# Attention stage: product with v one step later, gate tiles in halves at every step, first operands loaded during the scans, later ones ten steps ahead

## The edit

The product with v of step t-1 moves into step t, behind the transposes and half a gate tile of step t; each gate tile is made in two halves of 8 matmuls, one in an even and one in the odd step after it. Items are loaded at the seventh step of a head and rotated from the fourth step of the next; before, they were loaded at a head's first step and rotated from its second. The first two items, v and the rotation tables are loaded during the scans, v is reordered by ScalarE there instead of by VectorE after them, the first two score tiles and the transposes of v move ahead among the nine gate tiles that precede the steps, and small parts of the final-state output move with them. The buffers are laid out anew for this; no matmul is added or dropped.

```diff
@@ -618,6 +618,13 @@
...
 
+                if h in (22, 23):
+                    sp_first(e, h - 22)
+                elif h == 24:
+                    sp_v(e)
+                elif h == 30:
+                    sp_rope(e)
+
         def pool_tab(e, h):
...
                     wload(e)
+            pool_hx(e)
 
...
                     act_Y(e, r - 1)
+                if h in (27, 28):
+                    act_v(e, h - 27)
+            act_hx(e)
 
...
             for h in range(NHALF):
+                if h == NHALF - 1:
+                    dve_rope(e, 0, 0)
+                    dve_rope(e, 0, 1)
                 dve_half(e, h)
...
         kT3 = rb.take(2 * NTOK, BF16).rearrange("p (h t) -> p h t", h=2)
+        zsrc = [rb.take(NTOK, BF16) for _ in range(2)]
+        pexs.append(rb.take(640, BF16))
+        osbs = [rb.take(512, BF16)]
+        rb.at = Q2 + 3264
         v3 = rb.take(10 * 256, BF16).rearrange("p (a c) -> p a c", c=256)
-        mask3 = rb.take(8 * 640, BF16).rearrange("p (a n) -> p a n", n=640)
-        ck3 = rb.take(512, BF16).rearrange("p (h t) -> p h t", h=2)
-        cv3 = rb.take(512, BF16).rearrange("p (t c) -> p t c", t=2)
-        osbs = [rb.take(512, BF16) for _ in range(2)]
+        osbs.append(rb.take(512, BF16))
+        zsrc += [rb.take(NTOK, BF16) for _ in range(2)]
+
...
+
+        NPRE = 9
+        preF = []
+        for i in range(NPRE):
+            preF.append(ga_entry(i))
+            if i == 4:
+                hmF = [entry(("hm", x, 0)) for x in range(2)]
+
+
         modC, fillC, otC = {}, {}, {}
-        gi_ = 9
+        gi_ = NPRE
         for t, (h, qt, u, i, n) in enumerate(tiles):
-            if t % 5 == 1:
-                modC[t] = entry(("mod", plan_mod(), 0))
-            if t % 2 == 0 and gi_ < 48:
+            if t % 2 == 0:
+                continue
+            if gi_ < 48:
                 fillC[t] = ga_entry(gi_)
                 gi_ += 1
-            if i == 0 and u:
+            if t % 10 in (3, 7):
+                modC[t] = entry(("mod", plan_mod(), 0))
+            elif i == 1 and u:
                 otC[t] = entry(("ot", u - 1, 0))
...
+        def sp_rope(e):
+
+            e.wait_ge(s_p, 4 * 30)
             e.dma_start(out=ropeC, in_=din["ropeC"]).then_inc(s_rl, 16)
             e.dma_start(out=ropeS, in_=din["ropeS"]).then_inc(s_rl, 16)
-            sp_item(e, 0)
-            sp_item(e, 1)
-            sp_tile(e, "ga", 0, 0, TA0)
-            sp_tile(e, "ga", 0, 1, TA0 + 1)
-            e.wait_ge(s_y, 2 * 16)
-            e.wait_ge(s_ab, 2 * NHALF)
-            e.wait_ge(s_vsel, 1)
+
+        def sp_v(e):
+
+            e.wait_ge(s_y, 2 * 10)
             for kvh in range(2):
                 e.dma_start(out=vraw[kvh], in_=dout["vo"][kvh * 128:(kvh + 1) * 128, :]).then_inc(s_vl, 16)
+
+        def sp_first(e, j):
+
+            if j == 0:
+                for i in range(NST):
+                    e.wait_ge(s_stg[i], 16 * len(range(i, 36, NST)))
+                e.wait_ge(s_p, 4 * 20)
+            sp_item(e, j)
+
+        def sp_C(e):
+            for f in preF[:2]:
+                sp_tile(e, *ents[f], entT[f])
             sp_Y(e, 15)
-            for f in range(2, 9):
+            sp_item(e, 2)
+            sp_item(e, 3)
+            for f in preF[2:]:
                 sp_tile(e, *ents[f], entT[f])
             e.wait_ge(s_yst[0], 16 * 16)
             e.wait_ge(s_yst[1], 16 * 16)
-            e.wait_ge(s_hf, 3)
-            e.dma_start(out=dout["hfin"], in_=hf).then_inc(s_hst, 16)
             zq = [(m, g) for m in range(8) for g in range(8)]
-            nit = 2
+            nit = 4
             for t, (h, qt, u, i, n) in enumerate(tiles):
-                if qt == 0 and h < 7:
-                    for _ in range(2 if h == 2 else 1):
-                        sp_item(e, nit)
-                        nit += 1
+                if t == 4:
+                    e.wait_ge(s_hf, 3)
+                    e.dma_start(out=dout["hfin"], in_=hf).then_inc(s_hst, 16)
+                if nit < len(items) and (qt == 6 or (h == 2 and qt == 9)):
+                    sp_item(e, nit)
+                    nit += 1
                 if t in fillC:
                     f = fillC[t]
                     sp_tile(e, *ents[f], entT[f])
@@ -1069,12 +1108,9 @@
                     sp_z(e, *zq.pop(0))
             assert nit == len(items) and not zq
...
-        def pool_C(e):
-            e.wait_ge(s_y, 2 * 16)
-            e.wait_ge(s_ab, 2 * NHALF)
-            e.dma_start(out=mask3.rearrange("p a n -> p (a n)"), in_=din["mask"]).then_inc(s_cl, 16)
-            e.dma_start(out=ck3.rearrange("p a n -> p (a n)"), in_=din["ckT"]).then_inc(s_cl, 16)
-            e.dma_start(out=cv3.rearrange("p a n -> p (a n)"), in_=din["cv"]).then_inc(s_cl, 16)
+        def pool_hx(e):
+
+            e.wait_ge(s_y, 2 * 10)
...
             e.tensor_tensor(out=fs_, in0=fx, in1=fs_, op=ALU.subtract).then_inc(s_hx, 1)
-            e.wait_ge(s_vcp, 2)
+
+        def pool_C(e):
+
+            e.wait_ge(s_y, 2 * 15)
+            e.dma_start(out=mask3.rearrange("p a n -> p (a n)"), in_=din["mask"]).then_inc(s_cl, 16)
+            e.wait_ge(s_p, 4 * NHALF)
+            e.dma_start(out=ck3.rearrange("p a n -> p (a n)"), in_=din["ckT"]).then_inc(s_cl, 16)
+            e.dma_start(out=cv3.rearrange("p a n -> p (a n)"), in_=din["cv"]).then_inc(s_cl, 16)
             zb = 0
             nb = 0
...
+        def pe_ga(e, f, wv, k0, k1):
+
+            m, ti = ents[f][1:]
+            t0, n = TB[ti]
+            if k0 == 0:
+                pe_entry_free(e, f)
+            for k in range(k0, k1):
+                ins = e.matmul(bank(f % 2)[:, :n], lhsT=wv[:, k, :], rhs=xm3[:, k, t0:t0 + n], start=(k == 0), stop=(k == 15))
+            if k1 == 16:
+                ins.then_inc(s_tile, 1)
+
         def pe_C(e):
             wv = None
-            for f in range(6):
-                m, ti = ga[f]
-                if ti == 0:
+            for i, f in enumerate(preF):
+                if ents[f][2] == 0:
                     wv = wuse(e, 16)
-                pe_entry_free(e, f)
-                pe_tile(e, wv, ti, f % 2)
-                if f == 1:
+                if i == 5:
+                    for x in range(2):
+                        pe_entry_free(e, hmF[x])
+                        b = hmF[x] % 2
+                        e.matmul(bank(b)[:, 0:320], lhsT=psw_f, rhs=vsel[:, b * 320:(b + 1) * 320], start=True, stop=True).then_inc(s_hm, 1)
+                pe_ga(e, f, wv, 0, 16)
+                if i == 0:
                     pe_Y(e, 15)
-
-            e.wait_ge(s_vcp, 2)
-            e.wait_ge(s_mul, 2 * NHALF)
-            for j in range(20):
-                kvh, a = j // 10, j % 10
-                ins = e.transpose(bank(2 + j // 8).bitcast(BF16)[:, (j % 8) * 128:(j % 8 + 1) * 128], vfm[kvh][:, a * 128:(a + 1) * 128], ident_b)
-            ins.then_inc(s_vt, 1)
-            e.wait_ge(s_vsel, 1)
+                elif i == 1:
+
+                    e.wait_ge(s_vcp, 2)
+                    e.wait_ge(s_mul, 2 * NHALF)
+                    for j in range(20):
+                        kvh, a = j // 10, j % 10
+                        ins = e.transpose(bank(2 + j // 8).bitcast(BF16)[:, (j % 8) * 128:(j % 8 + 1) * 128], vfm[kvh][:, a * 128:(a + 1) * 128], ident_b)
+                    ins.then_inc(s_vt, 1)
+                elif i == 3:
+                    e.wait_ge(s_cl, 48)
+                    e.wait_ge(s_vtm, 4)
+
+                    e.wait_ge(s_vsel, 1)
+                    pe_scores(e, 0)
+                    pe_scores(e, 1)
             e.wait_ge(s_ye, 2 * 16)
-            for x in range(2):
-                e.matmul(bank(6 + x)[:, 0:320], lhsT=psw_f, rhs=vsel[:, x * 320:(x + 1) * 320], start=True, stop=True).then_inc(s_hm, 1)
-            for f in range(6, 9):
-                m, ti = ga[f]
-                if ti == 0:
-                    wv = wuse(e, 16)
-                pe_entry_free(e, f)
-                pe_tile(e, wv, ti, f % 2)
-            e.wait_ge(s_cl, 48)
-            e.wait_ge(s_vtm, 4)
-            pe_scores(e, 0)
-            pe_scores(e, 1)
-            e.wait_ge(s_hf, 3)
-            for t in range(NTA):
+            for t in range(NTA + 1):
                 if t + 2 < NTA:
                     pe_scores(e, t + 2)
-                pe_T(e, t)
+                if t < NTA:
+                    pe_T(e, t)
+                    f = fillC.get(t | 1)
+                    if f is not None:
+                        if t % 2 == 0 and ents[f][2] == 0:
+                            wv = wuse(e, 16)
+                        pe_ga(e, f, wv, 8 * (t % 2), 8 * (t % 2) + 8)
+                if t:
+                    pe_PV(e, t - 1)
                 if t in modC:
                     f = modC[t]
                     pe_entry_free(e, f)
                     pe_mod(e, ents[f][1], bank(f % 2)[:, 0:2])
-                if t in fillC:
-                    f = fillC[t]
-                    _, m, ti = ents[f]
```

(117 more changed lines are left out.)

## What the kernel has to compute

```python
proj = xm @ p['w_in']
u, q, k, v, g_s, g_a = jnp.split(proj, [o1, o2, o3, o4, o5], axis=-1)
y_ssm, h_re, h_im = ssm_branch(u, p, h0_re, h0_im)      # scans in both directions
q = apply_axial_rope(q, rope); k = apply_axial_rope(k, rope)
q = q * (HEAD_DIM ** -0.5)
# one block of 128 queries of one head: 384 keys of its window and 256 of the context
s_loc = jnp.where(valid, einsum(qblk, kblk), NEG_INF)
s_ctx = einsum(qblk, ck)
pr = softmax(concatenate([s_loc, s_ctx, sink_column]))
o = p_loc @ vblk + p_ctx @ cv
merged = sigmoid(g_s) * (y_ssm @ p['w_ssm_o']) + sigmoid(g_a) * (o @ p['w_attn_o'])
return merged @ p['w_out'], k, v, h_re, h_im
```

## The kernel as it stood

| | |
|---|---|
| measured, median of 3 (lowest to highest) | 2625.51 us (2624.91 to 2629.61) |
| the profiled execution's own time | 2613.02 us |
| its span on the slowest core | 2611.4 us (cores: 2590.5 to 2611.4) |
| TensorE matmul busy | 2240.7 us, 86% |
| VectorE busy | 1244.7 us, 48% |
| ScalarE busy | 720.0 us, 28% |
| GpSimd busy | 507.7 us, 19% |
| chain that ended last | TensorE 65%, DMA 12%, VectorE 11%, issue 5%, ScalarE 4% |

### One profiled run, no edit

How to read it: one execution, slowest core, us unless ns; L and a number is a source line. 1 busy time by engine, 2 the same in 40 slices (tenths; PEclk the granted TensorE clock), 3 DMA queues, 4 the chain that set the end, 5 groups by cost and what they waited for, 6 DMA issues and landing times.

```text
span 2611.4 us, 41096 instructions; the slowest of 8 cores (2590.5 to 2611.4 us)
## 1 busy us (share of the span) xinstructions
PE 2240.7 (86%) x15200; PEld 1338.5 (51%) x15200; DVE 1244.7 (48%) x1938; ACT 720.0 (28%) x1099; POOL 507.7 (19%) x567
## 2 busy tenths in 40 slices
PE   1579977777766777899997999999999999996996
PEld 0335545555434445455553555555555556774774
DVE  1439868888435545343226455555555552112112
ACT  3321145655322323333115222222222221000000
POOL 1111268888100000043100000000000001110110
PEclk9679989999887979999998999999999999998998
DMA  9999856676966646699853333333333337778874
GB/s 251 147 192 178 173 119 132 134 140 137 207 133 131 143 104 144 166 250 254 193 128 71 58 64 59 64 61 61 63 59 65 57 63 159 135 120 193 162 118 125
DMA packets 156163, 340.51 MB, mean 130 GB/s; under 512 B 42432, under 2 KB 88256, under 8 KB 155584
## 3 DMA queue, kind: packets, MB, share of 16 engines
q0 software_dynamic: 57216, 203.45, 46.2%
q1 hardware_dynamic: 98752, 134.43, 17.4%
HBM read 472.69 MB, written 63.31 MB: 205 GB/s over the span
## 4 chain that ended last, share of the span: by engine, by line
PE 65%; DMA 12%; DVE 11%; issue 5%; ACT 4%; SPq 2%; POOL 1%; POOLq 0%; DVEq 0%; ACTq 0%
PE psbig L1644 29%; PE psbig L1776 14%; PE psbig L724 8%; PE psbig L1505 5%; DMA arena<-q_D 3%; DMA arena<-wmod 3%; PE psbig L1484 3%; DMA arena<-sg_T 2%; PE psbig L1470 1%; DVE arena L518 1%; DVE arena L519 1%; DVE arena L517 1%; DMA arena<-ssmc 1%; DVE arena L1298 1%; PE psbig L1149 1%
## 5 line engine op out<-in xcount | busy, mean ns | idle before, releaser
L1644 PE MATMUL psbig<-arena 128*128 128x512 bf16 (+1 forms) x4128 | 746.0, 344 | 4.7 <-DVE arena L1681 4.7
L1644 PEld LDWEIGHTS psbig<-arena 128*128 128x128 bf16 x4128 | 404.2, 98 | 346.6 <-issue 7.3
L1776 PE MATMUL psbig<-arena 128*128 128x320 bf16 x2814 | 388.7, 299 | 0.0
L724 PE MATMUL psbig<-arena 128*128 128x480 bf16 (+1 forms) x1536 | 323.1, 368 | 9.9 <-DMA arena<-wgs 6.3
L1776 PEld LDWEIGHTS psbig<-arena 128*128 128x128 bf16 x2814 | 275.8, 98 | 107.5
L1657 ACT ACTIVATE arena<-psbig,arena 128x1280 f32<-128x1280 f32 x88 | 124.7, 1418 | 574.8 <-PE psbig L1644 573.9
L724 PEld LDWEIGHTS psbig<-arena 128*128 128x128 bf16 x1536 | 157.3, 105 | 145.2 <-issue 45.1
L1818 DVE SCALAR_TENSOR_TENSOR arena<-psbig,arena 128x256 f32<-128x256 f32 (+1 forms) x128 | 43.1, 380 | 345.4 <-PE psbig L1776 324.3
L1676 DVE SCALAR_TENSOR_TENSOR arena<-psbig,arena 128x159 f32<-128x159 f32 x88 | 33.7, 383 | 328.4 <-ACT arena L1657 328.4
L475 PE MATMUL psbig<-arena 128*128 128x480 bf16 (+1 forms) x864 | 158.3, 344 | 0.0
L1505 PE MATMUL psbig<-arena 128*128 128x480 bf16 (+1 forms) x768 | 145.6, 344 | 2.9 <-POOL arena L1448 2.9
(11 more groups left out here) (220 smaller groups left out, 2730.4 us busy)
## 6 DMA issues: line engine op xcount, KB each, us to landing
arena<-wmod POOLq DMA_DIRECT2D x96, 512.0 KB, 12.6
arena<-wdown POOLq DMA_DIRECT2D x64, 512.0 KB, 5.2
arena<-wupa POOLq DMA_DIRECT2D x44, 512.0 KB, 5.2
arena<-wupb POOLq DMA_DIRECT2D x44, 512.0 KB, 5.2
sg_T<-arena SPq DMA_DIRECT2D x64, 240.0 KB, 6.8
arena<-sg_T SPq DMA_DIRECT2D x64, 240.0 KB, 6.6
arena<-wdown POOLq DMA_DIRECT2D x32, 384.0 KB, 5.3
arena<-xT POOLq DMA_DIRECT2D x5, 2048.0 KB, 29.2
```

The source lines that it names most:

```text
L724: ins = e.matmul(bank(b)[:, :n], lhsT=wv[:, k, :], rhs=xm3[:, k, t0:t0 + n], start=(k == 0), stop=(k == 15))
L1644: ins = e.matmul(psbig[:, base + c0:base + c1], lhsT=wv[:, k, :], rhs=xm2v[:, k, c0:c1], start=(k == 0), stop=(k == 15))
L1776: ins = e.matmul(bs[t], lhsT=wv[:, k - k0, :], rhs=act_res3[:, k, c0:c0 + 320], start=(k == 0), stop=(k == 43))
```

## Timing with the edit

New time over old: 0.964, so faster.

The changed kernel takes 2530.39 us (median of 5 runs); the kernel before takes 2625.51 us (median of 5 runs beside it). The ratio is 0.964, with a 95% interval of 0.9613 to 0.9666. Some executions are slower, with a lower granted clock on the cores of one die or of both; the medians here are of all executions, the ratios and their intervals leave the slower ones out. The changed kernel's profiled execution spans 2527.5 us on the slowest core (cores: 2507.4 to 2527.5), against 2611.4 before.

The account below looks back on a forecast made before the run. No engine was taken as full in the attention steps; in-order TensorE's 103.5 us wait for copied probabilities held them up. 2625.5 - 88 (waits) - 8 (ahead) - 8 (clock) + 8 (DMA) = about 2530 us, range 2508 to 2565 us.

Parts of the forecast that it names:

- The two sources of the wait: Attention steps: TensorE's 103.5 us wait comes from uncovered VectorE maximum and copy in odd steps, and 48.7 us for late items.
- Halves or later product: Attention steps: half a gate tile per step and a product one step later give the copy over 1.5 us of other work.
- What stays of the waiting: Attention steps: 15 us of TensorE's 103.5 us wait kept as waiting, 88 us gained.
- The clock: Attention steps: a TensorE without pauses gets a better clock, as the stretch behind had 0.96 against 0.86 and 0.91; about 8 us.
- Ahead of the steps: Before the attention steps: the 9.5 us wait for v goes, against some VectorE and ScalarE work moved into the scans; 8 us gained.
- The crowded DMA engines: Same bytes in a shorter time bring the DMA share to some 0.8; 8 us charged for later weights and regrouped scan output.
- some seven steps: Attention steps: an item gets some seven steps, about 20 us, to land from DRAM.

## Looking back

### Why the prediction was right, and which of its terms were not

The main cause of the outcome is that the attention steps shrank from 326.3 to 224.4 us (mean of the cores), because TensorE's wait for the probabilities that VectorE copies, 103.5 us on the slowest core, fell to nothing at the product with v and 10.0 us at the transposes. About three quarters of the 101.9 us are such waits (all waits of TensorE in the steps, mean of the cores: 94.7 to 18.4 us); the rest is that the matmuls themselves ran faster (231.7 to 205.7 us busy). The runs show it from the other side. With the items loaded late again and nothing else, TensorE waited 72.9 us for the copy and the steps took 291.6 us. With the product back in its own step and whole gate tiles, it waited 76.5 us and they took 296.6 us. With all three undone they took 359.9 us.

**The two sources of the wait.** The prediction put the wait down to steps without gate work and to VectorE standing 48.7 us for late items, with the copy behind them in its queue. Both hold. On the slowest core before, 62.3 of the 103.5 us lie in steps without a gate tile and 39.5 us in the third step of a head, where the item loaded at the first is waited for. Undoing the early items in the changed kernel costs 67.2 us, undoing the gate halves and the later product 72.2 us, and undoing all three 135.5 us, so the two sources nearly add up (139.4 us). That is more than the 101.9 us gained, since with all undone the steps take 33.6 us more than in the kernel before. The two kernels have their gate tiles in different steps: in the third step of a head, where the kernel before has one, TensorE waited 39.5 us before and 64.7 us with all undone. No run moved the gate tiles alone. Measured from the kernel before, each part looks small: the steps were 34.7 us shorter with late items and 29.7 us with the other two parts undone, and in both cases about 19 us of that were lost outside the steps, so that 0.6% and 0.5% of the time remained (ratios 0.9941 and 0.9952), against 3.6% for the whole change.

**Halves or later product.** The prediction took them as one, which was the right unit, for each covers a good part of the copy alone. The later product alone (whole tiles kept) left 44.9 us of waits for the copy, the halves alone 33.8 us, neither 76.5 us, both 10.0 us.

**What stays of the waiting.** The prediction kept 15 us of waiting in the steps, 88 us less than before. The slowest core has 18.4 us left, 85 us less, 5.6 us of them for ScalarE to empty a gate tile's bank. On the mean of the cores the waits fell by 76 us, as the other cores had waited less before.

**The clock, mis-sized.** The prediction gave 8 us for a better clock. The same matmuls were busy 234.1 and 229.8 us on two cores before, at a granted clock of 0.88 and 0.90, and 205.6 us after, at 1.00, the full one of the two levels, 2.4 GHz: about 25 us. That it is the clock shows in the products: 234.1 x 0.88 and 229.8 x 0.90 are 206 and 207 us. The prediction had taken the next stage's 0.96 for what can be reached, and even that doesn't give its 8 us: 232.4 us of matmuls at some 0.885 would be about 214 us at 0.96, an estimated 18 us less. The Trainium skill, "TensorE: Matmul & The Clock Gate", section "What's actually happening", says that the clock is either half or full and that idleness brings the half. The traces agree: in 23 us without a matmul, from 681 to 704 us of the changed kernel, the granted clock was 0.53, and 0.50 from 685 us on.

**Ahead of the steps, the sign was wrong.** The prediction expected 8 us of gain from earlier loads of v and the first items. The 9.5 us wait for v is gone, but the steps begin 12.9 us later: the last half scan's first matmuls start 4.0 us later, and 8.9 us come behind them. Two operations of the first rotation now stand on VectorE in front of the last half scan, and they need tables that are asked for only at 673 us, right behind the 1280 KB of the attention mask. The second table landed in 21.3 us, where it had taken 7.6 us in the kernel before. VectorE stood 25.65 us, and TensorE 26.2 us for the scan. With these two operations put behind the scan the steps began 11.4 us earlier and the spans were 10.1 us shorter. Even so they began 1.5 us later than in the kernel before (719.3 us against 717.8), for now the first scores waited 15.1 us for the rotated items, whose tables landed no sooner. The Trainium skill, "DMA: Bandwidth & Descriptors", section "Issuing engines are not separate DMA queues", says that transfers of different engines run on the same 16 DMA engines and interleave; these landing times, with the mask asked for by GpSimd and the tables by SyncE, agree. I did not move the mask away to test it, so that it delays the tables is not shown.

**The crowded DMA engines.** The prediction charged 8 us for later landings of weights and scan output, at a share of 0.8. The share was 0.84 (before: 0.61), and the median 640 KB load of an item in the steps landed in 13.7 us instead of 7.8, yet no item was waited for and gate weights cost 0.3 us. It was close for one item. The prediction gave an item some seven steps, about 20 us, to land, which is so for this one only; the others loaded in the steps had 10 to 17 steps. The tight one was asked for at 816.1 us, had landed at 835.2 us and was rotated from 837.7 us, 2.5 us later, where every other item had landed 18 us or more ahead of its rotation (slowest core). What was lost, 5.7 us, came at the end: TensorE waits there for GpSimd at the barrier, 9.7 us instead of 4.7. By the traces, GpSimd's last loads are released by the last gate tile, which now ends nearer to the end of the steps; no run tried this.

**The sum.** Steps and clock were forecast at -96 us and came to -101.9, with too much for the waits (-88 against -76, mean of the cores) and too little for the clock (-8 against -26); -8 ahead of them came to +12.9; +8 for transfers became +5.7 at the end. Forecast was -96 us in all, and these parts give -83.3 us. That the predicted 2530 us met the measured 2530.4 us is therefore partly luck. The low term for the clock and the wrong sign ahead of the steps cancel in part. The rest is that the measured medians lie 95.1 us apart and the profiled executions 83.9 us, for the kernel before was profiled in an execution of 2613.0 us, 12.5 us below its median. In fifteen other executions of it the time lay 10.4 to 29.2 us above the mean span of its cores, in the changed kernel's four only 9.7 to 12.6 us. No term of the prediction spoke of this.

### What to carry to other kernels

When an in-order engine waits in a loop, list every cause that can be last in that wait, here an uncovered chain and a late load, and size each by undoing it in the finished kernel as well as by adding it to the old one: undone alone they cost 72.2 and 67.2 us of the steps, added alone they gained 34.7 and 29.7 us over a kernel whose gate tiles stood elsewhere. Two covers for the same cause don't add up in this way: without the later product 23.5 us came back, without the halves 27.1 us, without both 72.2 us. A load's lead counts in time, not in steps, so it must grow when the steps get shorter: at the same lead of one step VectorE stood 48.7 us for the items in steps of 4.1 us and 70.8 us in steps of 3.6 us. And an operation moved forward in an in-order queue must have its data by then: two rotation products in front of the last scan cost about 10 us for tables that were still on their way.

### What was not expected of the hardware

The same matmuls of the steps took 205.6 us of TensorE time instead of 230 to 234 once its waits were below 20 us in 224 us; the granted clock of the whole stretch was 1.00, with TensorE busy 92% of it (205.6 / 224.5). With waits of 0.7 and 1.0 us on average, over forty of them, it stayed at 0.99 and 1.00 (33.8 us of waits with the halves alone, longest 2.1 us; 44.9 us with the later product alone, longest 1.7 us). Two runs waited nearly the same in all: 14 waits for the copy, of up to 15.6 us and 72.9 us together (late items), came with a clock of 0.88, and 41 waits of up to 3.2 us, 76.5 us together (later product and halves undone), with 0.94. In the second of these the clock of the slowest core fell to half nine times in the steps, eight times during a wait of 3.1 or 3.2 us or within 1 us behind it; next to the other 33 waits, of 2.3 us at most, it fell only once. With the halves alone the matmuls were busy some 8 us longer than in the changed kernel at nearly the same clock (213.8 us at 0.99), so there the busy time holds something besides the clock, and what it is stays open. In these runs the clock follows the length of the single wait more than the sum.

A 640 KB load of a table landed in 7.6 us in the kernel before, issued right behind the other table of 640 KB. In the changed kernel, where both were issued within 2 us behind a load of 1280 KB from another engine's queue, it landed in 21.3 us.
